# Experts on rows cut in two halves, weights in a fourth slot, and four experts' weights requested at the start of the choice of experts

## The diff under test

- Rows of `x` and `y` in DRAM are seen as 1024 (and 2048) half rows of 512 channels. The table holds indices of half rows, for 128 partitions: partitions 0 to 63 the first halves, 64 to 127 the second halves. Each gather and scatter moves 128 half rows of 2 KB instead of 64 rows of 4 KB.
- The turning is four full 128x128 transposes instead of eight 64x128 ones. The layout of gate and up in the slots changes with it: channel (h, p, k), so each partition gets two pieces of 4 KB where it got one of 8 KB.
- The product by w_down puts the two column halves on output partitions 0 to 63 and 64 to 127 of one bank, the halves alternating; ScalarE then scales all in one activation of 128x512 where it had two of 64x512.
- Weights have four slots, and the weights of four experts are requested at the start of `choose`. The fourth slot of w_down lies in `y_t`; `e` and `taken` move into `y`.

```diff
--- before.py
+++ after.py
@@ -39,8 +39,8 @@
...
 STRIP = {640: 0, 512: 256}
-EXPERT_SLOTS = 3
-EARLY = 2
+EXPERT_SLOTS = 4
+EARLY = 4
 DECAY = math.exp(-0.5)
...
@@ -721,6 +721,11 @@
...
+def half_rows(t):
+    return t.rearrange("s (h d) -> (s h) d", h=2)
 def choose(c, lg, weights, e, taken, table, most, x_dram, first):
...
@@ -736,15 +741,16 @@
...
         share = c.sb(ctx, "share", [P, 2, NT, NE])
-        where, most_u = c.sb(ctx, "where", [P, 2, NT, CAP]), c.sb(ctx, "most_u", [P, 1], mybir.dt.uint32)
+        where, most_u = c.sb(ctx, "where", [P, 2, NT, 2 * CAP]), c.sb(ctx, "most_u", [P, 1], mybir.dt.uint32)
         ps = c.ps(ctx, "lists", [P, 2, 512])
...
         ahead, total = counts[:, 0:NT, :], counts[:, NT, :]
-        of_lists = ps[0:CAP, 1, 2 * NE:3 * NE]
-        lists = ps[0:CAP, 1, 0:2 * NE].rearrange("p (w e) -> p w e", w=2)
+        of_lists = ps[:, 1, 2 * NE:3 * NE]
+        lists = ps[:, 1, 0:2 * NE].rearrange("p (w e) -> p w e", w=2)
         xg, gi, xg_in, indexed = first
+        offset, x_halves = c.sb(ctx, "offset", [P, 1]), half_rows(x_dram)
         with c.stage() as block:
...
@@ -764,7 +770,7 @@
...
                         pe.wait_ge(placed, r * NT + i + 1)
-                        mm = pe.matmul(ps[0:CAP, 1, 0:2 * NE], where[:, r, i, :], whom[:, r, i].rearrange("p w e -> p (w e)"),
+                        mm = pe.matmul(ps[:, 1, 0:2 * NE], where[:, r, i, :], whom[:, r, i].rearrange("p w e -> p (w e)"),
                                        start=(r == 0 and i == 0), stop=(r == 1 and i == NT - 1))
...
@@ -786,17 +792,18 @@
...
                 nc.gpsimd.memset(mr[:, NT, :], 0.0).then_inc(cleared, 1)
-                nc.gpsimd.memset(xg[:, 0:2, :], 0.0).then_inc(cleared, 1)
+                nc.gpsimd.memset(xg, 0.0).then_inc(cleared, 1)
                 pool.wait_ge(cleared, 2)
...
                     pool.wait_ge(indexed, u + 1)
-                    pool.indirect_dma_start(out=xg[:, u, :], out_offset=None, in_=x_dram,
+                    pool.indirect_dma_start(out=xg[:, u, :], out_offset=None, in_=x_halves,
                                             in_offset=bass.IndirectOffsetOnAxis(ap=gi[:, u, :], axis=0),
-                                            bounds_check=S - 1, oob_is_err=False).then_inc(xg_in[u], 16)
+                                            bounds_check=2 * S - 1, oob_is_err=False).then_inc(xg_in[u], 16)
...
                 run = Chain(dve, chain)
+                run(nc.vector.tensor_scalar(offset[:], c.const("half")[:, 1:2], 4.0 * S, None, ALU.add))
                 run(nc.vector.memset(gl[:], NEG))
...
@@ -839,7 +846,8 @@
...
                     for i in range(NT):
-                        nc.vector.tensor_scalar(where[:, r, i, :], c.const("column"), place[:, r, i:i + 1], None, ALU.is_equal
+                        nc.vector.tensor_scalar(where[:, r, i, :].rearrange("p (u j) -> p u j", u=2),
+                                                c.const("column").unsqueeze(1).broadcast_to([P, 2, CAP]), place[:, r, i:i + 1], None, ALU.is_equal
                                                 ).then_inc(placed, 1)
...
@@ -847,7 +855,7 @@
...
                 dve.wait_ge(listed, 1)
-                run(nc.vector.tensor_scalar(table[:].rearrange("p e w -> p w e"), lists, float(2 * S), None, ALU.add))
+                run(nc.vector.tensor_scalar(table[:].rearrange("p e w -> p w e"), lists, 2.0, offset[:], ALU.mult, ALU.add))
                 for u in range(2):
...
@@ -876,7 +884,8 @@
...
                     sp.wait_ge(d_in[n], 16)
-                    sp.wait_ge(xg_in[n], 16)
+                for u in range(2):
+                    sp.wait_ge(xg_in[u], 16)
...
@@ -977,6 +986,11 @@
...
+def expert_rows(w):
+    return w.rearrange("(h p k) n -> p h k n", h=2, p=P)
 def experts_by_token(c, table, weights, scattered, x_dram, y_dram, w_gate, w_up, w_down, room_yg, small, wgu, wd, gu_in, d_in, first):
...
@@ -989,10 +1003,10 @@
...
         xs = c.sb(ctx, "xs", [P, 2, KT, 2 * CAP], F32R)
-        si = c.sb(ctx, "si", [CAP, 2, 1], U32)
+        si = c.sb(ctx, "si", [P, 2, 1], U32)
         gu, sl = small[:, 0:2 * HID], small[:, 2 * HID:2 * HID + 4 * CAP].rearrange("p (u d) -> p u d", u=2)
         ht = small[:, 4 * HID:4 * HID + 4 * CAP].rearrange("p (u d) -> p u d", u=2)
-        yg = room_yg.rearrange("p (u k) s -> p u (k s)", u=2)
+        yg, x_halves, y_halves = room_yg, half_rows(x_dram), half_rows(y_dram)
         ps = c.ps(ctx, "ps", [P, 8, 512])
...
@@ -1013,10 +1027,10 @@
...
                     for n, w in enumerate((w_gate, w_up)):
-                        sp.dma_start(wgu[:, s, n], w[j].rearrange("(p k) n -> p k n", p=P)).then_inc(gu_in[s], 16)
+                        sp.dma_start(wgu[:, s, n].rearrange("p (h k) n -> p h k n", h=2), expert_rows(w[j])).then_inc(gu_in[s], 16)
                     if j >= SLOTS:
-                        sp.wait_ge(yd, 2 * (j - SLOTS) + 2)
-                    sp.dma_start(wd[:, s], w_down[j].rearrange("(k p) n -> p k n", p=P)).then_inc(d_in[s], 16)
+                        sp.wait_ge(yd, j - SLOTS + 1)
+                    sp.dma_start(wd[s], w_down[j].rearrange("(k p) n -> p k n", p=P)).then_inc(d_in[s], 16)
...
@@ -1030,19 +1044,19 @@
...
                     pool.sem_inc(steps_taken, 1)
-                    pool.indirect_dma_start(out=xg[:, u, :], out_offset=None, in_=x_dram,
+                    pool.indirect_dma_start(out=xg[:, u, :], out_offset=None, in_=x_halves,
                                             in_offset=bass.IndirectOffsetOnAxis(ap=gi[:, u, :], axis=0),
-                                            bounds_check=S - 1, oob_is_err=False).then_inc(xg_in[u], 16)
+                                            bounds_check=2 * S - 1, oob_is_err=False).then_inc(xg_in[u], 16)
...
                     index(si[:, u, :], j, 1, count)
-                    pool.wait_ge(y_out, 2 * j + 2)
+                    pool.wait_ge(y_out, j + 1)
                     pool.sem_inc(steps_taken, 1)
-                    pool.indirect_dma_start(out=y_dram, out_offset=bass.IndirectOffsetOnAxis(ap=si[:, u, :], axis=0),
-                                            in_=yg[:, u, :], in_offset=None, bounds_check=2 * S - 1, oob_is_err=False
+                    pool.indirect_dma_start(out=y_halves, out_offset=bass.IndirectOffsetOnAxis(ap=si[:, u, :], axis=0),
+                                            in_=yg[:, u, :], in_offset=None, bounds_check=4 * S - 1, oob_is_err=False
                                             ).then_inc(scattered[u], 16)
...
@@ -1060,8 +1074,8 @@
...
                         pe.wait_ge(x_split, j)
-                    for k in range(KT):
-                        mm = pe.transpose(rows_ps[:, k, :], xg[:, j % 2, k:D:KT], c.const("ident", CAP)[:, 0:CAP])
+                    for k in range(KT // 2):
+                        mm = pe.transpose(ps[:, 5, k * P:(k + 1) * P], xg[:, j % 2, k:512:KT // 2], c.const("ident"))
                     mm.then_inc(tx, 1)
...
@@ -1072,8 +1086,9 @@
...
                         for k in (2 * p, 2 * p + 1):
-                            pe.matmul(ps[:, 0, :], xs[:, u, k, :], w_hi[:, k, :], start=(k == 0), stop=False)
-                            mm = pe.matmul(ps[:, 0, :], xs[:, u, k, :], w_lo[:, k, :], start=False, stop=(k == KT - 1))
+                            x = xs[:, u, 2 * (k % 4) + k // 4, :]
+                            pe.matmul(ps[:, 0, :], x, w_hi[:, k, :], start=(k == 0), stop=False)
+                            mm = pe.matmul(ps[:, 0, :], x, w_lo[:, k, :], start=False, stop=(k == KT - 1))
                         mm.then_inc(used, 1)
...
@@ -1090,12 +1105,12 @@
...
                     if j >= 2:
-                        pe.wait_ge(y_out, 2 * (j - 1))
-                    for half in range(2):
-                        for m in range(2):
-                            mm = pe.matmul(ps[0:CAP, 1 + 2 * u + half, :], ht[:, u, m * CAP:(m + 1) * CAP],
-                                           wd[:, j % SLOTS, m, half * 512:half * 512 + 512], start=(m == 0), stop=(m == 1))
-                        mm.then_inc(yd, 1)
+                        pe.wait_ge(y_out, j - 1)
+                    for m in range(2):
+                        for half in range(2):
+                            mm = pe.matmul(ps[CAP * half:CAP * half + CAP, 1 + u, :], ht[:, u, m * CAP:(m + 1) * CAP],
+                                           wd[j % SLOTS][:, m, half * 512:half * 512 + 512], start=(m == 0), stop=(m == 1))
+                    mm.then_inc(yd, 1)
...
@@ -1126,10 +1141,8 @@
...
                         act.wait_ge(scattered[u], 16 * (j // 2))
-                    for half in range(2):
-                        act.wait_ge(yd, 2 * j + half + 1)
-                        nc.scalar.activation(yg[:, u, half * 512:half * 512 + 512], ps[0:CAP, 1 + 2 * u + half, :], ACT.Copy,
-                                             scale=weights[:, j:j + 1]).then_inc(y_out, 1)
+                    act.wait_ge(yd, j + 1)
```

(24 more changed lines are left out.)

## What the kernel has to compute

```python
def one_seq(xs):                       # xs: 512 x 1024
    lg = (xs @ wr_g) + br_g
    pg = jax.nn.softmax(lg, axis=-1)
    ptop, gsel = lax.top_k(pg, 1)
    ...
    lv, esel = lax.top_k(le, MOE_TOPK)          # 2 of the group's 8
    we = jax.nn.softmax(lv, axis=-1) * ptop
    ...
    hg = jnp.einsum('sd,edh->seh', xs, w_gate)  # w_gate, w_up: 32 x 1024 x 256
    hu = jnp.einsum('sd,edh->seh', xs, w_up)
    h = jax.nn.silu(hg) * hu * gate[..., None]
    return jnp.einsum('seh,ehd->sd', h, w_down) # w_down: 32 x 256 x 1024
```

## Where the time went without the edit

| | |
|---|---|
| time, median of 3 runs | 2326.8 us (2324.3 to 2329.9) |
| the profiled execution | 2329.8 us, span 2328.0 us |
| TensorE busy over the span | 93% |
| VectorE, ScalarE, GpSimd busy | 56%, 38%, 6% |
| granted TensorE clock, mean | 0.936 of full speed |
| DMA, mean | 127 GB/s |

### Its profile

How to read it: one execution, slowest core, us unless ns; L and a number is a source line. 1 busy time by engine, 2 the same in 40 slices (tenths; PEclk the granted TensorE clock), 3 DMA queues, 4 the chain that set the end, 5 groups by cost and what they waited for, 6 DMA issues and landing times. The chain is left out here.

```text
span 2328.0 us, 29568 instructions
## 1 busy us (share of the span) xinstructions
PE 2158.7 (93%) x11296; PEld 1646.3 (71%) x11296; DVE 1299.2 (56%) x2127; ACT 888.2 (38%) x1463; POOL 135.0 (6%) x159
## 2 busy tenths in 40 slices
PE   8798998989996999996999889999989998899997
PEld 6587775656775666663777678888767776788886
DVE  2652447766445665553345676964444457688544
ACT  4421233123232776664334423332333343233223
POOL 0000002300000233230000000000000000000000
PEclk8785999989996999998999999999989999999999
DMA  6220432222324899985332223222433222142213
GB/s 187 76 78 2 132 96 68 78 81 69 112 91 172 325 367 362 365 316 198 113 122 42 68 65 127 86 91 91 149 100 116 58 87 69 55 149 73 91 50 118
DMA packets 218665, 296.42 MB, mean 127 GB/s; under 512 B 48413, under 2 KB 182765, under 8 KB 210297
## 3 DMA queue, kind: packets, MB, share of 16 engines
q1 hardware_dynamic: 213402, 286.09, 37.0%
q0 software_dynamic: 5120, 8.40, 1.1%
HBM read 283.12 MB, written 22.07 MB: 131 GB/s over the span
## 5 line engine op out<-in xcount | busy, mean ns | idle before, releaser
L1552 PE MATMUL acc<-x_hi,w_hi 128*128 128x512 f32 x1432 | 579.5, 405 | 16.1 <-DVE w_lo L1503 12.8
L1553 PE MATMUL acc<-x_lo,w_hi 128*128 128x512 f32 x1432 | 567.3, 396 | 0.0
L1554 PE MATMUL acc<-x_hi,w_lo 128*128 128x512 f32 x1432 | 566.6, 396 | 0.0
L1473 ACT CAST w_hi<-raw 128x1024 fp32r<-128x1024 f32 x179 | 186.8, 1045 | 618.4 <-PE acc L1554 586.8
L1503 DVE TENSOR_TENSOR w_lo<-raw,w_hi 128x1024 fp32r<-128x1024 f32 x173 | 211.6, 1224 | 347.9 <-ACT w_hi L1473 345.1
L1552 PEld LDWEIGHTS acc<-x_hi,w_hi 128*128 128x128 f32 x1432 | 274.6, 192 | 82.4 <-DVE w_lo L1503 13.8
L1554 PEld LDWEIGHTS acc<-x_hi,w_lo 128*128 128x128 f32 x1432 | 273.8, 191 | 60.5
L1553 PEld LDWEIGHTS acc<-x_lo,w_hi 128*128 128x128 f32 x1432 | 274.7, 192 | 59.0 <-issue 2.2
L1165 DVE TENSOR_TENSOR w_lo<-wgu,w_hi 128x1024 fp32r<-128x1024 f32 x128 | 151.0, 1220 | 63.0 <-ACT w_hi L1123 62.7
L1123 ACT CAST w_hi<-wgu 128x1024 fp32r<-128x1024 f32 x128 | 127.9, 1047 | 40.5 <-DMA wgu<-in_moe_w_up 34.6
L1096 PE MATMUL ps<-wd,y 128*64 128x512 f32 x256 | 116.7, 598 | 0.7 <-DVE y L1181 0.7
(11 more groups left out here) (563 smaller groups left out, 3219.9 us busy)
## 6 DMA issues: line engine op xcount, KB each, us to landing
raw<-in_w_in SPq DMA_DIRECT2D x60, 1024.0 KB, 5.6
raw<-in_w_gate SPq DMA_DIRECT2D x40, 1024.0 KB, 5.6
wgu<-in_moe_w_gate SPq DMA_DIRECT2D x32, 1024.0 KB, 7.7
wgu<-in_moe_w_up SPq DMA_DIRECT2D x32, 1024.0 KB, 11.0
wd<-in_moe_w_down SPq DMA_DIRECT2D x32, 1024.0 KB, 5.3
raw_b<-in_w_branch SPq DMA_DIRECT2D x56, 256.0 KB, 2.8
room<-in_w_out SPq DMA_DIRECT2D x3, 2048.0 KB, 8.2
y_t<-in_w_out SPq DMA_DIRECT2D x3, 2048.0 KB, 10.5
```

The source lines that it names most:

```text
L1473: self.nc.scalar.copy(self.w_hi[n % 2], self.weights(n)).then_inc(self.rounded, 1)
L1552: pe.matmul(acc, hi, tile.hi[:, k, :], start=(k == 0), stop=False)
L1553: pe.matmul(acc, hi, tile.lo[:, k, :], start=False, stop=False)
L1554: mm = pe.matmul(acc, lo, tile.hi[:, k, :], start=False, stop=(k == KT - 1))
```

## A guess before measuring

The prediction took the DMA to set the pace in the experts' stage, with TensorE just as full. A stream ending about 4 us earlier plus about 8 us less at the end gave minus 12 to 14 us: 2313 us, range 2294 to 2330.

## On the chip

Change in run time: -1.0%.

The changed kernel takes 2304.9 us (median of 3 runs, 2303.2 to 2305.2); before it was 2326.8 us. The ratio is 0.9898, with a 95% interval of 0.9882 to 0.9914: 22 us faster. The prediction said 2313 us (2294 to 2330).

What follows compares the result with a forecast made beforehand.

Steps and rivals of the forecast that it cites:

- The DMA is just as full: Experts' stage: DMA at 368 GB/s, share 0.98, sets the pace; TensorE's savings show at most 0.1 to 0.2 us an expert.
- the stream of weights ends about 4 us earlier: Experts' stage: early fetch fills DMA idle time, but new idling offsets most; net, the DMA stream ends about 4 us earlier.
- The store of the largest count is held behind the early weights: Start of experts' stage: store of `most` queues behind 12.6 MB, lands near 761, so the stage starts some 13 us later.
- The DMA idles some 12 to 16 us again: Start of experts' stage: slots free only after the late start, so the DMA idles 12 to 16 us, about as before.
- At the end TensorE works off a shorter rest, about 8 us less: End of experts' stage: two wd blocks at half length and no TensorE backlog, about 8 us less.
- The opposite case: Experts' stage: waiting TensorE granted 1.2 GHz for a third of experts, 14 us each, about 2365 us; slower: chance 0.11.

## Looking back

### Why the prediction was right in direction and in range, and wrong in what carries the gain

**Main cause.** An expert took 9.35 us before and 8.48 us after, because the DMA brings the weights at 406 GB/s instead of 363. Before, the stream ran short once for every expert: in the 3 us behind six requests in a row it moved 254 to 320 GB/s, in the changed kernel 389 to 409. Two parts of the change account for most of it, with about equal weight. First, before, TensorE was the engine that never waited (200.0 of 200 us busy), and the requests for new weights hang on its w_down products: the sync engine waited 173 of 200 us for them. With only the two column halves of the w_down product put on different output partitions, its eight passes fell from 3.65 to 1.94 us, the DMA rose to 383 GB/s and the kernel took 2313.7 us (ratio 0.9946, 0.9930 to 0.9963). Second, half rows: a kernel with column halves, 4 KB pieces and whole rows did 381 GB/s and took 2314.9 us (ratio 0.9938); a kernel that has half rows, with turnings and scalings doubled to make up the old work, did 400 GB/s and took 2303.1 us (ratio 0.9890). Why half rows let the stream recover faster stays open: the gathers and scatters move the same bytes. An uneven spread of 64 whole rows over the 16 DMA engines would do it, but this is a guess that nothing here tests. From the ratios, the column halves are worth 12 to 13 us and the half rows 11; the fourth slot adds 6 us (397 to 405 GB/s; the two intervals just overlap), and fetching four experts early instead of two costs 9. The Trainium skill, "TensorEngine Tiling (Array Packing)", Key Properties, says that different tiles of the array can load weights and multiply in parallel; by that rule two products of 64 output columns would overlap, and the trace agrees (3.65 to 1.94 us), whichever order the halves are issued in.

**"The DMA is just as full" was wrong, and is the step that failed.** The prediction took the busy share of 0.98 at 368 GB/s for the DMA's limit, so that the time taken from TensorE (1.7 us of w_down passes forecast, 1.71 measured) would hardly show, 0.1 to 0.2 us an expert; it was 0.87 us. The share says that packets were under way, not that no more bytes could have been. In the kernel before, the row of 730 to 740 us, with 394 GB/s at a share of 0.96 while only weights came in, already contradicted the limit. So the term "the stream of weights ends about 4 us earlier" was mis-sized: from its first request to its last landing the stream took 311.4 us before and 292.2 us after, 19.2 us less, although it lost 12.4 us at the start.

**"The store of the largest count is held behind the early weights" was right.** Forecast: the first turning some 13 us later; measured 12.4 us (23.1 to 35.5 us after the first request). The sync engine waited 15.2 us for the store, before 2.3 us. About 3 of the 12.4 us come ahead of the store: each of the last six early requests kept the sync engine 1.4 to 2.9 us, where the first six took 0.4 to 0.7, and the store went out 17.7 us after the first request instead of 14.7. With the third and fourth expert requested behind the store the first turning came after 27.2 us, and the kernel took 2293.4 us (ratio 0.9859, 0.9835 to 0.9882). The Trainium skill, "DMA: Bandwidth & Descriptors", Queues, rings and completion order, says that each DMA engine consumes a queue's descriptors in ring order; the store then waits for the weights ahead of it, and the trace agrees: in the changed kernel the DMA moves 408 GB/s until 762 us and 8 GB/s from 764 on, and TensorE starts at 766 us.

**"The DMA idles some 12 to 16 us again" was right in size.** In the changed kernel the slots come free late, and there are two gaps (the last two columns are the DMA's share and its GB/s):

```profile
765.00:774.00 9.00, 5.04 (x13) 3.91 (x14) 5.99 (x6) 5.49 (x7) 1.21 (x2) 0.50 0.05 15
780.00:785.00 5.00, 5.00 (x28) 3.19 (x26) 4.49 (x5) 4.93 (x7) 0.29 (x2) 1.00 0.14 43
```

That is 8.6 + 4.3 = 13 us idle. In the second gap the next expert's w_down waits for the first expert's w_down product (the sync engine waited 10.1 us for it), and the requests behind it on the sync engine wait with it.

**"At the end TensorE works off a shorter rest, about 8 us less" was right in kind, and 2 us too large.** The last megabyte landed 26.1 us ahead of the next stage before and 20.4 us after: 5.8 us less. With the column halves alone, and three slots, it was 21.4 us, so the shorter w_down product gives most of it. Before, the stream stopped within a few us; in the changed kernel it thins out slowly. First the kernel before, then the changed one (columns as above):

```profile
1032.00:1040.00 8.00, 8.00 (x33) 4.71 (x31) 4.72 (x7) 5.60 (x9) 1.12 (x2) 1.00 0.98 345
1040.00:1048.00 8.00, 8.00 (x36) 4.94 (x36) 4.30 (x6) 4.24 (x7) 1.12 (x2) 1.00 0.05 12
```
```profile
1000.00:1008.00 8.00, 7.01 (x36) 4.69 (x34) 4.86 (x6) 5.05 (x8) 2.47 (x4) 1.00 1.03 408
1008.00:1016.00 8.00, 7.00 (x35) 4.78 (x35) 4.60 (x6) 4.78 (x8) 2.47 (x4) 1.00 0.89 351
1016.00:1024.00 8.00, 7.04 (x36) 4.68 (x35) 5.09 (x7) 5.28 (x9) 1.22 (x2) 1.00 0.23 90
```

ScalarE's casts for the last expert waited 2.7 us for gate and up, until 1020.13, while the mean share was already down to a third. That the 16 engines finish at different times would explain the slope; it is argued, not shown.

**Why it came out at 2305 and not at 2313.** The forecast had 4 us from a stream that ends earlier and 8 us from the shorter rest. Counted the same way, the stage gained 19.2 and 5.8 us, 25.0 in all (in the two profiled executions, whose spans differ by 24.6 us; the medians differ by 22). The measured time lies within the forecast range, but the term that carries the gain was five times as large as forecast, and nothing in the forecast told of it.

**The opposite case did not come about, but its mechanism did, in small.** The fear was that TensorE, once it waits, would be granted 1.2 GHz for a third of the experts. In 200 us of the experts the mean granted clock was 0.97. There are short spells at the lower level (PEclk 0.50 of full speed, third column from the right):

```profile
895.00:897.00 2.00, 1.35 (x9) 1.12 (x9) 2.00 (x3) 1.67 (x3) 0.00 (x0) 0.97 1.03 398
897.00:898.00 1.00, 1.00 (x4) 0.81 (x3) 0.57 (x2) 0.00 (x0) 0.62 (x1) 0.50 1.06 426
```

TensorE had waited for a third of the 2 us ahead of this one; seven matmuls from 897.26 on took 0.62 to 0.63 us each instead of 0.39.

### What to carry to other kernels

A DMA share near 1 is no proof that the DMA is the limit: compare its GB/s with the best that any stretch of the same trace reaches with the same kind of transfer, cut the time at the requests to see dips that a mean hides (265 and 420 GB/s here, in a mean of 363), and look at which engine never waits. A small store that a branch depends on should be issued ahead of the bulk prefetch on its queue, or the prefetch can cost more than it saves (here 9 us). When indirect transfers run beside a stream, the way they are cut can change the rate of the whole (381 to 400 GB/s here). When stretches of two kernels are compared, both must end at the same event: with one slot more, "the last request" lies one expert earlier.

### What the runs showed of the hardware

- The eight fp32 passes of two 64-column products of 512 columns take 1.94 us when the two write to different output partitions (0 to 63 and 64 to 127), and 3.65 us when both write to 0 to 63 (there in two banks, in the faster form in one); the order in which they are issued makes no difference.
- Gathering and scattering 128 half rows of 2 KB instead of 64 rows of 4 KB raised what the DMA moved from 381 to 400 GB/s, with the same bytes to move for an expert; the gain lies in the 3 us behind each request (279 to 348 GB/s with whole rows, 373 to 408 with half rows); cutting the weights' own pieces from 8 KB to 4 KB did nothing (383 and 381 GB/s).
- The DMA's busy share was 0.99 at 363 GB/s and 1.03 at 406 GB/s.
- Twelve requests of 1 MB issued in a row on the sync engine took it 0.4 to 0.7 us each for the first six and 1.4 to 2.9 us each for the last six.
